# Eight identity products behind each of the first four weight slabs of pass 0

## What was changed

Behind the seven products of each of the slabs 0 to 3, TensorE multiplies the identity by itself eight times, 128x128 each, into the bank of `("t", 1, 0)`. Nobody reads these results. The bank is taken with `take` at the head of `first_blocks`; the call of `transposes(1, 0)` at slab 6 takes it again, with the same condition.

```diff
             def first_blocks():
                 bs = [PL[("in", name, 0)][0] for name in FIRST]
+                spare = take(("t", 1, 0))
                 for kb in range(KB):
                     e.wait_ge(s_win[0][kb], 16)
                     if kb % 2 == 0:
                         read_out(("t", 0, kb // 2))
...
                         if kb == KB - 1:
                             ins.then_inc(s_fill[b])
+                    if kb < 4:
+                        for _ in range(8):
+                            e.matmul(ps[:, spare, 0:128], lhsT=ident_b[:], rhs=ident_b[:], start=True, stop=True)
```

## What the kernel has to compute

```python
def hybrid_layer(x, mem, pre_w, mem_norm_w, w_in, conv_w, pool_w, pool_scale, w_kv, w_out, post_w):
    h = rmsnorm(x, pre_w)                      # x: (8, 4096, 1024) float32
    proj = h @ w_in                            # 1024 x 2816
    xc, bg, cg, gc, xp, gp, q, ga = jnp.split(proj, splits, axis=-1)
    y_conv = bg * short_conv_causal(cg * xc, conv_w)
    y_pool = multiscale_pool(xp, pool_w, pool_scale)
    y_att = memory_attention(q, rmsnorm(mem, mem_norm_w), w_kv)
    y = jnp.concatenate([y_conv * jax.nn.silu(gc),
                         y_pool * jax.nn.silu(gp),
                         y_att * jax.nn.silu(ga)], axis=-1) @ w_out
    return x + rmsnorm(y, post_w)
```

## The kernel as it stood

| what | value |
|---|---|
| median of 3 runs | 477.05 us (476.6 to 477.59) |
| profiled execution | 476.96 us |
| its span, slowest core (core 7) | 475.4 us |
| spans of the eight cores | 473.4 to 475.4 us |
| PE, TensorE matmul, busy | 456.9 us (96%) |
| DVE, VectorE, busy | 332.6 us (70%) |
| ACT, ScalarE, busy | 259.3 us (55%) |

### One profiled run, no edit

The page is one execution under the profiler, slowest core; times in us unless marked ns, Lnnn a source line. Parts: engine busy times, 40 slices in busy tenths (PEclk is TensorE's granted clock), DMA queues, the critical chain, the costliest instruction groups (busy, mean ns, idle before and its releaser), DMA issues.

```text
span 475.4 us, 8272 instructions; the slowest of 8 cores (473.4 to 475.4 us)
## 1 busy us (share of the span) xinstructions
PE 456.9 (96%) x2413; PEld 210.4 (44%) x2413; DVE 332.6 (70%) x501; ACT 259.3 (55%) x513; POOL 34.8 (7%) x84
## 2 busy tenths in 40 slices
PE   2799999999999999999999999999999999999994
PEld 2544655444444444444444444444444444444442
DVE  3521388898888389854898468963998558852886
ACT  5544696665643665465554655456643733446343
POOL 4910010010000000000001000000001000000000
PEclk9989999999999999999999999999999999999999
DMA  7999999748118911981248511891139021511124
GB/s 219 228 159 207 164 189 235 223 78 233 45 45 201 320 56 66 201 265 45 90 106 239 187 45 45 168 311 53 71 85 224 21 90 44 153 69 46 44 90 177
DMA packets 44989, 65.86 MB, mean 139 GB/s; under 512 B 27801, under 2 KB 30994, under 8 KB 44946
## 3 DMA queue, kind: packets, MB, share of 16 engines
q1 hardware_dynamic: 39680, 56.40, 39.9%
q0 software_dynamic: 5216, 8.91, 12.3%
q10 hardware_dynamic: 50, 0.01, 0.0%
HBM read 51.16 MB, written 16.78 MB: 143 GB/s over the span
## 4 chain that ended last, share of the span: by engine, by line
PE 93%; DMA 4%; issue 0%; DVE 0%; DVEq 0%; ACT 0%; POOL 0%; ACTq 0%; POOLq 0%
PE ps_all L358 62%; PE ps_all L463 23%; DMA w_in_sb<-w_in 3%; PE ps_all L342 2%; PE ps_all L425 2%; PE ps_all L446 1%; DMA xin<-x 1%; PE ps_all L435 1%; PE ps_all L472 1%; PE ps_all L381 0%; PE ps_all L369 0%; PE ps_all L405 0%; PE ps_all L413 0%; DVE xT L816 0%; PE ps_all L319 0%
## 5 line engine op out<-in xcount | busy, mean ns | idle before, releaser
L358 PE MATMUL ps_all<-xT,w_in_sb 128*128 128x512 bf16 x1352 | 299.2, 379 | 0.2 <-DVE xT L816 0.2
L358 PEld LDWEIGHTS ps_all<-xT,w_in_sb 128*128 128x128 bf16 x1352 | 131.0, 99 | 162.4 <-issue 11.1
L463 PE MATMUL ps_all<-w_out_sb,YT 128*128 128x512 bf16 x496 | 111.5, 379 | 0.0
L924 DVE SCALAR_TENSOR_TENSOR tpost<-ps_all,rstd_y,postw_bc 128x1024 f32<-128x1024 f32 x28 | 35.9, 1282 | 61.9 <-ACT rstd_y L537 61.8
L463 PEld LDWEIGHTS ps_all<-w_out_sb,YT 128*128 128x128 bf16 x496 | 48.5, 98 | 58.5 <-issue 0.2
L529 ACT ACTIVATE junk<-ps_all 128x1024 bf16<-128x1024 f32 (+1 forms) x33 | 32.8, 993 | 59.8 <-PE ps_all L463 59.1
L863 DVE SCALAR_TENSOR_TENSOR sB<-sA,wcol 128x525 f32<-128x525 f32 (+1 forms) x48 | 36.5, 760 | 5.0
L929 DVE TENSOR_TENSOR xr<-tpost,xr 128x1024 f32<-128x1024 f32 x28 | 34.3, 1225 | 7.4 <-DVE tpost L924 5.0
L524 ACT ACTIVATE E<-ps_all 128x512 bf16<-128x512 f32 x64 | 33.1, 613 | 10.0 <-PE ps_all L425 10.0
L529 ACT ACTIVATE junk<-xin 128x1024 bf16<-128x1024 f32 x28 | 29.5, 1054 | 3.7 <-DMA xin<-x 2.4
L606 ACT ACTIVATE ta<-U,pcol 128x512 f32<-128x512 f32 x24 | 16.4, 713 | 26.4 <-DVE U L882 26.4
(11 more groups left out here) (98 smaller groups left out, 360.8 us busy)
## 6 DMA issues: line engine op xcount, KB each, us to landing
xr<-x SPq DMA_DIRECT2D x32, 512.0 KB, 12.1
xin<-x SPq DMA_DIRECT2D x28, 512.0 KB, 8.4
out<-xr SPq DMA_DIRECT2D x28, 512.0 KB, 2.7
w_in_sb<-w_in POOLq DMA_DIRECT2D x8, 288.0 KB, 41.4
w_in_sb<-w_in POOLq DMA_DIRECT2D x8, 224.0 KB, 16.9
w_in_sb<-w_in POOLq DMA_DIRECT2D x8, 192.0 KB, 22.6
out<-xin SPq DMA_DIRECT2D x3, 512.0 KB, 2.6
E<-w_kv POOLq DMA_DIRECT2D x1, 1024.0 KB, 36.2
```

The lines of the kernel that those rows point to most:

```text
L358: ins = e.matmul(ps[:, b, :], lhsT=weights(name, kb), rhs=xT[c % 2][:, kb, :], start=(kb == 0), stop=(kb == KB - 1))
L463: ins = e.matmul(ps[:, b + half, :], lhsT=YT[c % 2][:, kb, i * 128:(i + 1) * 128], rhs=w_out_sb[:, kb, half * 512:(half + 1) * 512], start ...
L924: e.scalar_tensor_tensor(out=tpost[:].rearrange("p (a f) -> p a f", a=2), in0=ps[:, b:b + 2, :], scalar=rstd_y[:, i:i + 1], in1=postw_bc[: ...
```

## A guess before measuring

TensorE was taken as bound by weight-slab arrival up to slab 2, then by its own work; core 7: 475.4 - 1.4 (half clock) + 0.9 (products) = 474.9 us, slowest core gaining about 0.5 us; predicted 476.5 us, range 475.6 to 477.8 us.

## On the chip

Run time stayed within half a per cent, up by 0.17%.

The changed kernel takes 477.65 us (median) against 476.73 us for the kernel before in the same comparison. The ratio is 1.0017 with a 95% interval of 1.001 to 1.0024: slower by 0.17%, where a gain of 0.5 us was forecast. Medians are over all executions; in a few of them (571.31 us is one) the cores of one die had a lower granted clock throughout, and the ratios leave these out.

The account below looks back on a forecast made before the run.

Parts of the forecast that it names:

- a gain of 0.5 us: Slowest core, as the cores level out: core 7 from 475.4 to about 474.9 us, core 1 from 473.9 to 474.8 us.
- the half clock before the change, and that it would go: Core 7, behind the 2.14 us idle wait for slab 2: half clock costs about 1.4 us, which the change saves.
- so I expect the clock to stay up: Ahead of slab 2: late slab 0 and the products shorten the idle stretch from 2.1 to about 1 us, avoiding half clock.
- strongest counter-case: Held-back slab 0: about 1.7 us idle, clock falls on some core, plus 0.9 us: 477.9 us; slower by over 0.2%: 0.20.
- the added work: Eight identity products take about 0.5 us; those behind slabs 2 and 3 push everything back by about 0.9 us together.
- the sum under the range: Core 7: 475.4 - 1.4 + 0.9 = 474.9 us, with the clock expected to stay up.
- fall into waits: Identity products behind slabs 0 and 1: their time falls into waits, so only those behind slabs 2 and 3 are counted.
- the start of slab 0: Early take of bank 4 holds slab 0 until VectorE's last copy, 18.35 in place of 17.24 us, absorbed by slab 2's wait.

## Afterwards

### Why the prediction was wrong

**The main cause.** The stage at the start works through the input weights in slabs of 128 rows as they land. The change makes TensorE wait for PSUM bank 4 ahead of the first of them, slab 0, about 2.0 us on most cores, and behind this wait the granted clock is at 0.50 (1.2 GHz) on some cores through slabs 0 and 1, which takes 1.67 us more on such a core. The identity products behind slabs 0 to 3 have used up the slack that would have hidden it. With only that wait filled by 32 more identity products the kernel took 476.36 us (ratio 0.9996 to before) in place of 477.57 us (1.0025). With the wait kept and no products behind the slabs it took 475.83 us (0.9988). With all the products and the bank taken behind slab 0 it took 476.44 us (1.0004). Against the kernel before, each ingredient alone costs nothing that was measured; the half clock on top of the wait and the products costs about 1.2 us (477.57 against 476.36 us, on two chips; 1.0 to 1.4 us by the ratios).

**Why the parts do not add up.** Roughly, a core goes on to the next stage when the later of two things is done. Slabs: the fourth came at 24.1 to 24.5 us on about half of the cores that waited for it (23.9 to 26.5 us over all), and at least 9.3 us of work stand behind it, which gives about 33.9 us (24.54 to 33.88 us on core 0 with the early wait alone). TensorE's own list, counted from the start of slab 0: 15.66 us at full clock with the 32 products, 15.55 us at half clock without them, 17.33 us with both. For a slab 0 at 18.3 us that is 34.0, 33.9 and 35.6 us. One burden still ends about when the slabs allow; two do not.

**Right: the half clock before the change, and that it would go.** The prediction priced the fall behind the 2.14 us wait for slab 2 at 1.4 us on core 7 and said the shorter wait would end it. In the profile after the change core 7 waits for slab 2 no more, no core is below full clock from 24 to 28 us, and core 7 took 474.7 us in place of 475.4 us (one execution each). The early wait alone, with no products, made the kernel 0.12% faster (475.83 us). The products themselves brought nothing: with bank 4 taken behind slab 0, no core of the profile was below full clock from 18 to 28 us, and the kernel took 476.44 us against 476.68 us before, a ratio of 1.0004.

**Wrong: "so I expect the clock to stay up".** This is the step that failed. The prediction looked at the idle stretch ahead of slab 2 and left the one that the change makes ahead of slab 0 to its strongest counter-case. It took that stretch as 1.7 us, up to the end of VectorE's last copy; it measured 2.02 us or more on seven of eight cores, as the first product began 0.36 us behind that end (18.72 and 19.08 us on core 7). The clock fell on three of eight cores in each of the two profiles of the change, always behind 2.02 us or more; the three cores that were idle there for 1.81 us or less, in these profiles and in that of the early wait alone, kept full clock.

In neither of the two profiles did a core at half clock end last, so the link to the kernel's time rests on the other executions. The six cores at half clock had a mean clock of 0.994 or 0.995 over the whole span, the ten others 0.996 or more. By this mark the slowest core was one at half clock in 27 of the 31 executions compared (18 of 21 and 9 of 10); with the stretch filled and all products kept this was so in none of 11. What the prediction gave as its counter-case (a held-back slab 0, an early fall of the clock, the added work on top, 477.9 us) is what happened, at 477.65 us. That this time also lies inside the predicted range of 475.6 to 477.8 us was luck: the sum under the range has the clock up.

The Trainium skill, in TensorE: Matmul & The Clock Gate, Part 1, says that a clock gate sets the rate by how busy TensorE has been recently, and that the point at which full rate sets in varies from run to run. The traces agree with the first and show such a spread for the fall to half: behind the same 2.02 us of idle core 3 fell and cores 0 and 5 did not. The same page of the Trainium skill, under "Wait — 56ns, not 53.3ns?", gives 106.7 and 55.6 ns from one 128-column matmul to the next at half and full clock; the eight identity products took 0.85 us (106 ns each) on core 3 at half clock and 0.45 us (56 ns each) at full.

**Wrong in size: the added work.** The sum counted the products behind slabs 2 and 3 alone, 0.9 us (two groups of its "about 0.5 us" would be 1.0 us; a group measured 0.45 us), and let those behind 0 and 1 fall into waits. With the late slab 0 no wait for a slab of over 0.15 us shows on six of eight cores, and where none is left all four groups count, 4 x 0.45 = 1.8 us. With only the 16 products behind slabs 0 and 1 kept, a core at half clock took 0.89 us longer than one at half clock without any, and the kernel took 476.47 us and not the 475.8 us of the early wait alone. At full clock the added work is partly hidden: with the stretch ahead of slab 0 filled, the kernel took 476.36 us with the 32 products and 475.91 us without, 0.45 us apart, on two chips and with overlapping intervals of the ratios.

**Wrong in size: the start of slab 0.** The prediction took 18.35 us, the end of VectorE's last copy, from core 7 alone and left out the 0.36 us from there to the first product. On other cores of the kernel before that copy ended as late as 15.88 + 3.23 = 19.11 us, as on its core 3:

```profile
15.88 3.23 DVE L816 TENSOR_SCALAR xT<-ps_all,pcol 128x512 bf16<-128x512 bf16 x8 [0.43 <-PE ps_all L306]
```

In the profile after the change slab 0 began at 18.14 to 20.32 us. With little or no waiting for slabs such a delay reaches the end: core 5 began at 20.32 us and ended at 475.3 us with its clock up, core 1 began at 20.08 us, lost another 0.55 us to late slabs and ended last, at 475.6 us, also at full clock, and in a second profile of the change the slowest core (475.8 us) was again one at full clock, whose slab 0 began at about 20.7 us. Before the change a late x was mostly hidden behind the slabs: core 3 ended at 474.0 us, the other cores at full clock at 473.4 to 473.9 us.

**What stays open.** How much of the 1.2 us is late x and not the clock was not separated by a run. The spans of the cores give an estimate: in the 21 and 10 executions of the change the slowest core took 476.1 and 475.9 us (medians), the slowest of those with a mean clock above 0.995 took 475.1 and 475.0 us, and with the stretch filled the slowest core took 474.8 us. By that about 0.9 to 1.0 us is the clock and 0.2 to 0.3 us the rest; it is rough, as a maximum over fewer cores comes out lower. In the profiles with the stretch filled no core began slab 0 after 19.53 us, while three of sixteen did in those of the change, and nothing in the fill would bring x earlier. Why some cores fall and others do not behind an equal wait also stays open.

### What to carry to other kernels

Products that are to keep the clock up must themselves wait for nothing: here a destination whose bank was still being read made the idle stretch that they were to prevent. Even placed without that wait they gained nothing here (476.44 against 476.68 us), so what they add to TensorE's list has to be weighed against what the clock costs. Place such a wait behind the work that can already run, or fill the time ahead of it. In a stage bound by arrivals, add up TensorE's own list from its first start as well as the arrivals: here the wait, the dummy work and the half clock each seemed free until together they passed the arrivals, and from there every further part of a microsecond reached the end.

### What the runs showed that was not expected

A wait alone made the kernel faster: holding slab 0 back until the last copy, with nothing else changed, gave 475.83 us against 476.68 us, a ratio of 0.9988. In the profiles the half clock moves from slabs 2 and 3, where it takes about 1.4 us on the core that ends last, to slabs 0 and 1, where it costs almost nothing: over its eleven executions the cores with a mean clock of 0.995 or less averaged 473.7 us and the others 473.6 us. With the same wait filled by identity products, and no half clock in the profile, the kernel took 475.91 us, a ratio of 0.9987, so the gain does not hang on where the half clock falls. It also narrows the spread of executions, to 475.63 to 476.36 us; those of the kernel before on the same chip ran from 475.4 to 477.6 us.

TensorE was seen at half clock behind idle stretches of 2.02 and 2.03 us with 24 back-to-back products just ahead of them, and behind 2.14 and 2.29 us on cores 7 and 6 of the kernel before. It was also seen to stay at full clock behind stretches as long (2.02 us on cores 0, 1, 5 and 7 after the change, 2.33 us on core 4 of the kernel before).
